# A grouped mixture-of-experts stage: its slots in an even order, small transposes in another PSUM bank, ScalarE's steps a split later

## The chip, the cores and the metric

The kernel runs on one core of one Trainium2 chip. The metric is the device time of one execution in microseconds. Every execution was profiled or timed on the same kind of core, and a time given for several runs is their median.

## The reference

Two layers of a decoder trunk run over 256 tokens of width 1024. Each has a token mixer (attention, a state-space scan and a short convolution) and a channel mixer. The channel mixer of the second layer, which concerns us, is a mixture of experts: each token goes to two of eight experts, each a SwiGLU with a hidden width of 3584.

```python
def moe_swiglu(h, w_router, w1, w3, w2):
    ...
    top_logits, top_idx = lax.top_k(logits, TOP_K)
    gates = jax.nn.softmax(top_logits, axis=-1)
    ...
    def expert_block(args):
        x_blk, e = args
        return swiglu(x_blk, w1[e], w3[e], w2[e])   # (silu(x @ w1) * (x @ w3)) @ w2
    ...
    y = jax.ops.segment_sum(yb * gate_buf[:, None].astype(yb.dtype), tok_buf, num_segments=n)
```

All is float32. The eight experts' weights are 3 x 1024 x 3584 numbers each, 352 MB in all, so the stage reads them at the rate at which the memory gives them and splits them for TensorE on the way.

## The kernel before, in words

TensorE multiplies in a format of fewer bits, so each float32 weight is split in two: ScalarE (ACT) casts a megabyte of weights, "hi" (line 1169, `stage_hi`), VectorE (DVE) subtracts it from the weights, "lo" (line 1806, `lo_ring`), and TensorE (PE) makes one product of both. Such a megabyte is a **slot**. SyncE (SP) loads it into a ring of six (`RING`), and a slot of the ring is free again when PE is done with the product six slots before (semaphore `st_used`).

The experts are sorted by size. The biggest is done first, alone, and a loop does the remaining ones at the end. Between them stands the **group**: 210 slots in an order that is written by `group()`. One expert with up to 256 rows ("B", big) is interleaved with four with up to 64 rows ("S", small). Each expert's hidden width is cut in chunks of 512 columns: 7 big chunks (`ch`) and 4 x 7 = 28 small chunks (`c`). A chunk takes six slots: w1 in two halves, w3 in two halves, w2 in two halves. `group()` puts a big slot and then as many small slots behind it as `behind` says; the six numbers of `behind` belong to the big chunk's six slots.

PE's product of a big slot is in lines 1898 to 1900, of a small one in lines 2226 to 2228. A small product puts the weights' hi part and lo part on 64 rows each, and the two halves are folded by a matmul with `fold`. The engines run their own small steps between slots, by three tables `GROUP_PE`, `GROUP_ACT`, `GROUP_DVE`, which say behind which slot's product, split or lo a step stands. The steps of a small chunk, in order of their dependence:

- ACT `s1` (line 1179) and `s3` (line 1184) copy the first and the third product (w1, w3) out of PSUM.
- PE `sT` (line 2355) folds and transposes both into PSUM; ACT `silu` (1189), DVE `act` (1813), ACT `hi` (1194), DVE `lo` (1817) make the activations for w2's product.

Those of a big chunk: ACT `bsilu` (1212), DVE `bact` (1825), PE `bT` (2363), ACT `bhi` (1218), DVE `blo` (1829), and DVE `bsum` (1841), which adds w2's product to a running sum. Then there are the one-off steps: `rows` gathers the tokens of the next small expert (PE line 2190, ACT 1087, DVE 1583), `raw` and `sum` fold a finished small expert's output (ACT 1201 and 1206, PE 2368), and `places` works out the addresses for the loop behind the group.

PSUM has eight banks. Bank 6 (`SUP`) holds a small chunk's first product, bank 7 (`SGATE`) its third. Each engine runs its own instructions strictly in order; a step that waits holds back all that stands behind it on its engine.

Of the kernel before, what the change touches and what calls it, by code (L numbers as in the profile page):

```python
# [6 lines left out]
ALU = mybir.AluOpType  # L7
# [7 lines left out]
P = 128  # L15
# [16 lines left out]
KT = D // P  # L32
# [105 lines left out]
def group():  # L138


    small = []
    for c in range(NSMALL * NCH):
        small += [("S", "w1", c, 0), ("S", "w1", c, 1), ("S", "w3", c, 0), ("S", "w3", c, 1)]
        if c:
            small += [("S", "w2", c - 1, 0), ("S", "w2", c - 1, 1)]
    small += [("S", "w2", NSMALL * NCH - 1, 0), ("S", "w2", NSMALL * NCH - 1, 1)]
    slots = []
    for ch in range(NCH):
        behind = [3, 1 if ch == 0 else 3, 6, 6, 3, 3] if ch < NCH - 1 else [6, 6, 6, 6, 2, 0]
# [21 lines left out]
def s_at(c):  # L171

    return max(AT["S", "w3", c, 1], AT["S", "w2", c - 1, 1] if c else 0)


def b_at(ch):
    return AT["B", "w3", ch, 1] + 3


def sum_at(j):  # L180
    return AT["S", "w2", NCH * j + NCH - 1, 1]
# [7 lines left out]
def half_order(ch):  # L189
# [7 lines left out]
                    *[(b_at(ch), ("bT", ch)) for ch in BS], *[(sum_at(j) + 3, ("sum", j)) for j in range(NSMALL - 1)],  # L197
                    (s_at(PLACES_C), ("places", 0)), (sum_at(NSMALL - 1), ("next", 0)),
                    (G_SLOTS, ("sum", NSMALL - 1)))
GROUP_ACT = steps_at((2, ("y0", 0)),  # L200
                     *[(AT["S", "w1", c, 1] + 2, ("s1", c)) for c in CS], *[(AT["S", "w3", c, 1] + 2, ("s3", c)) for c in CS],
                     *[(s_at(c) + lag(c), ("silu", c)) for c in CS], *[(s_at(NCH * j - 1) + 2, ("rows", j)) for j in range(1, NSMALL)],
                     *[(s_at(c) + lag(c) + 1, ("hi", c)) for c in CS],
                     *[(AT["B", "w1", ch, 1] + 2, ("bsilu", ch)) for ch in BS], *[(b_at(ch) + 2, ("bhi", ch)) for ch in BS],
                     *[(sum_at(j) + 2, ("raw", j)) for j in range(NSMALL - 1)],
# [4 lines left out]
                     *[(AT["B", "w3", ch, 1] + 2, ("bact", ch)) for ch in BS], *[(b_at(ch) + 2, ("blo", ch)) for ch in BS],  # L210
                     *[(AT["B", "w2", ch, 1] + 2, ("bsum", ch)) for ch in BS],
                     (14, ("gates", 0)), (50, ("back", 0)),
                     (s_at(PLACES_C - 2) + 2, ("select", 0)), (s_at(PLACES_C) + 2, ("places", 0)),
                     (G_SLOTS, ("next", 0)))
# [114 lines left out]
def build(nc, x, c, w_mod, b_mod, norm_mix_pre, norm_mix_post, norm_ffn_pre, norm_ffn_post,  # L329
# [68 lines left out]
    with ExitStack() as ctx:  # L398
# [500 lines left out]
        def _(act):  # L899
# [184 lines left out]

            def gathered_small(n):
                act.wait_ge(gx_done, n)
                nc.scalar.copy(sx[:, :, 0:SMALL], ps[:, SGATE, :].rearrange("p (k n) -> p k n", k=KT)).then_inc(gx_hi, 1)

# [27 lines left out]
            def expert(job, first):  # L1116
                def split(i):
                    split_of(job, i)

                def silu(ch):  # L1120
                    act.wait_ge(st_used, ahead(job) + (ND + slot_of("w1", ch) + 1))
                    if ch:
                        act.wait_ge(m_ac, job * NCH + ch)
                    nc.scalar.activation(m_silu[:], ps[:, UPB, :], ACT.Silu).then_inc(m_sl, 1)

                def transposed(ch):
                    act.wait_ge(m_tp, job * NCH + (ch + 1))
# [12 lines left out]
                for ch in range(1, NCH + 1):  # L1140
                    o = 4 if ch == 1 else 6 * ch - 2
                    split(o)
                    split(o + 1)
                    if first and ch == NCH - 1:
                        gathered_small(1)
                        gathered_big(2, xb_hi)
                    if ch < NCH:
                        split(o + 2)
                        split(o + 3)
                        silu(ch)  # L1150
                        transposed(ch - 1)
                        split(o + 4)
                        split(o + 5)
                    else:
                        transposed(ch - 1)
                        if first:
                            gathered_big(4, xe_hi)
                        else:
                            gathered_hi(job + 1)
# [5 lines left out]
            for g in range(G_SLOTS):  # L1165
# [4 lines left out]
                for step, c in GROUP_ACT.get(g, ()):  # L1170
# [14 lines left out]
                    elif step == "silu":  # L1185
                        act.wait_ge(s_tp, c + 1)
                        if c:
                            act.wait_ge(s_ac, c)
                        nc.scalar.activation(s_silu, ps[:, SUP, 0:FCH // 2], ACT.Silu).then_inc(s_sl, 1)
                    elif step == "hi":  # L1190
# [4 lines left out]
                    elif step == "rows":  # L1195
                        gathered_small(5 + c)
                    elif step == "raw":
# [36 lines left out]
        def _(dve):  # L1234
# [345 lines left out]

            def gathered_small(n):
                dve.wait_ge(gx_hi, n)
                nc.vector.tensor_tensor(sx[:, :, SMALL:], ps[:, SGATE, :].rearrange("p (k n) -> p k n", k=KT),
                                        raw(sx[:, :, 0:SMALL]), ALU.subtract).then_inc(gx_lo, 1)
# [160 lines left out]
            def expert(job, first):  # L1745
# [15 lines left out]
                for ch in range(1, NCH + 1):  # L1761
# [11 lines left out]
                    if first and ch == NCH - 1:  # L1773
                        gathered_small(1)
                        gathered_big(2, xb_hi, xb_lo)
# [27 lines left out]
            for g in range(G_SLOTS):  # L1803
# [4 lines left out]
                for step, c in GROUP_DVE.get(g, ()):  # L1808
                    if step == "act":
                        dve.wait_ge(s_sl, c + 1)  # L1810
                        if c:
                            dve.wait_ge(s_th, c)
                        nc.vector.tensor_tensor(s_act, s_silu, ps[:, SUP, FCH // 2:], ALU.mult)
                        nc.vector.drain().then_inc(s_ac, 1)
# [4 lines left out]
                    elif step == "rows":  # L1819
                        gathered_small(5 + c)  # L1820
                    elif step == "bact":
# [59 lines left out]
        def _(pe):  # L1881
# [303 lines left out]

            def gather_small(j):

                for kt in range(KT):
                    for t in range(TT):
                        last = mm(ps[:, SGATE, kt * SMALL:(kt + 1) * SMALL], h_tok[:, t, kt * P:(kt + 1) * P],  # L2190
                                  gsel[:, G_SMALL + j, t, 0:SMALL], start=(t == 0), stop=(t == TT - 1))
                last.then_inc(gx_done, 1)
# [37 lines left out]
            def expert(job, first=False):  # L2230
# [20 lines left out]
                for ch in range(NCH + 1):  # L2251
# [15 lines left out]
                    if first and ch == NCH - 2:  # L2267
                        pe.wait_ge(gsel_ready, 1)
                        gather_small(0)
                    if ch:  # L2270
# [24 lines left out]
            for g, (who, kind, c, h) in enumerate(GROUP):  # L2295
# [26 lines left out]
                elif kind != "w2":  # L2322
                    if kind == "w1" and h == 0:
                        if c:
                            pe.wait_ge(s_ac, c)
                        if c and c % NCH == 0:
                            pe.wait_ge(gx_lo, 5 + c // NCH)
                    if kind == "w3" and h == 0 and c == PLACES_C + 1:
                        pe.wait_ge(xidx_ready, 1)
                    bank = SUP if kind == "w1" else SGATE  # L2330
# [17 lines left out]
                for step, c in GROUP_PE.get(g, ()):  # L2348
                    if step == "sT":

                        pe.wait_ge(s_out, 2 * c + 2)
                        for b, part in enumerate((s_up, s_gate)):
                            for k in range(4):
                                at = b * (FCH // 2) + k * SMALL
                                last = mm(ps[:, SUP, at:at + SMALL], part[:, k * P:(k + 1) * P], fold[:], start=True, stop=True)  # L2355
                        last.then_inc(s_tp, 1)
                    elif step == "rows":
                        gather_small(c)
                    elif step == "bT":
# [5 lines left out]
                    elif step == "sum":  # L2365
# [4 lines left out]
                        last.then_inc(ssum_done, 1)  # L2370
                    elif step == "places":
                        places(1)
# [49 lines left out]
```

## Time and profile before

| what | value |
| --- | --- |
| median of three runs | 1795.31 us (1795.31, 1790.07, 1795.5) |
| the profiled execution's own time | 1791.45 us |
| its span | 1789.8 us |
| mean granted TensorE clock | 0.977 |
| HBM read | 492.84 MB, 281 GB/s over the span |
| the group's 210 slots | 850.76 to 1516.49 us |

How to read it: the span is the time from the first to the last instruction of the profiled execution. The busy times of the engines overlap. The granted clock is TensorE's, as a part of full speed. The group takes a little over a third of the span, and all its instructions stand in the rows below by line.

### The profile page before, as it was taken

To read this page: it belongs to the slowest core of one execution; us is meant where nothing else is said; L and a number is where in the kernel's file an instruction comes from. 1 tells how busy PE (TensorE), PEld (TensorE's weight loads), DVE (VectorE), ACT (ScalarE), POOL (GpSimd) and SP (SyncE) were. 2 spreads that over 40 slices of the span, in tenths; PEclk is the share of its full clock that TensorE was granted. 3 is DMA by queue.
4 is the path that set the end of the run, shared out by engine and by line. 5 is a ranking of instruction groups with operands and counts; after the bars stand their busy time and mean duration, and the time that the engine had idled before them with its cause. 6 is when DMAs were issued, how large, how long until landed. Compare 5 with 4: busy or idle time off the path is not lost.

```text
span 1789.8 us, 23460 instructions
## 1 busy us (share of the span) xinstructions
PE 1671.0 (93%) x8869; PEld 1372.4 (77%) x8869; DVE 1396.6 (78%) x1438; ACT 1017.1 (57%) x967; POOL 57.6 (3%) x84
## 2 busy tenths in 40 slices
PE   5999979999999899999999999999999999999996
PEld 5988868999898877778776766776677766788875
DVE  4887677888787775897687878877877887888877
ACT  1644533343453443766667667676766676667663
POOL 1000100000100001000000000000000000010120
PEclk9998999999998898999999999999999999999999
DMA  9545656888544563997899889889998999999993
GB/s 309 163 152 166 233 167 224 270 285 277 191 151 158 180 218 135 371 344 275 322 341 338 325 317 355 326 327 339 353 331 310 340 352 344 333 380 358 362 388 147
DMA packets 270304, 503.70 MB, mean 281 GB/s; under 512 B 12646, under 2 KB 113272, under 8 KB 270200
## 3 DMA queue, kind: packets, MB, share of 16 engines
q1 hardware_dynamic: 262736, 489.72, 77.5%
q0 software_dynamic: 3072, 11.01, 1.7%
q10 hardware_dynamic: 4392, 1.57, 0.4%
q8 instruction: 66, 1.08, 0.2%
q14 instruction: 38, 0.31, 0.1%
HBM read 492.84 MB, written 9.44 MB: 281 GB/s over the span
## 4 chain that ended last, share of the span: by engine, by line
issue 43%; PE 36%; DVE 12%; ACT 4%; POOL 1%; DMA 1%; ACTq 1%; DVEq 1%; POOLq 1%; SPq 0%
PE ps L1898 7%; PE ps L1900 7%; PE ps L1899 7%; DVE lo_ring L1806 7%; PE ps L2227 4%; PE ps L2226 4%; ACT stage_hi L1169 3%; PE ps L2355 3%; DVE lo_ring L1550 2%; DMA weight_ring<-in_moe_w_dram 1%; PE ps L2190 1%; ACT stage_hi L1099 1%; DVE xn L1841 1%; POOL rstd L828 1%; POOL y_back L892 0%
## 5 line engine op out<-in xcount | busy, mean ns | idle before, releaser
L1806 DVE TENSOR_TENSOR lo_ring<-weight_ring,stage_hi 128x2048 fp32r<-128x2048 f32 x210 | 473.8, 2288 | 124.0 <-ACT stage_hi L1169 123.3
L1169 ACT CAST stage_hi<-weight_ring 128x2048 fp32r<-128x2048 f32 x210 | 395.0, 1911 | 22.0 <-DMA weight_ring<-in_moe_w_dram 21.3
L1550 DVE TENSOR_TENSOR lo_ring<-weight_ring,stage_hi 128x2048 fp32r<-128x2048 f32 x126 | 283.7, 2287 | 40.9 <-ACT stage_hi L1099 40.2
L1099 ACT CAST stage_hi<-weight_ring 128x2048 fp32r<-128x2048 f32 x126 | 235.3, 1912 | 45.2 <-DMA weight_ring<-in_moe_w_dram 44.3
L1898 PE MATMUL ps<-h_hi,stage_hi 128*128 128x256 f32 x800 | 233.2, 291 | 8.9 <-DVE h_lo L1263 7.1
L1300 DVE TENSOR_TENSOR lo_ring<-weight_ring,stage_hi 128x2048 fp32r<-128x2048 f32 x81 | 184.9, 2292 | 69.0 <-ACT stage_hi L964 61.6
L1899 PE MATMUL ps<-h_lo,stage_hi 128*128 128x256 f32 x800 | 229.3, 287 | 0.0
L1900 PE MATMUL ps<-h_hi,lo_ring 128*128 128x256 f32 x800 | 229.0, 286 | 0.0
L964 ACT CAST stage_hi<-weight_ring 128x2048 fp32r<-128x2048 f32 x81 | 153.6, 1905 | 125.8 <-DMA weight_ring<-in_w_in_dram 63.5
L1898 PE MATMUL ps<-stage_hi,xe_hi 128*128 128x512 f32 x448 | 182.3, 407 | 8.3 <-DVE lo_ring L1550 6.9
L1899 PE MATMUL ps<-lo_ring,xe_hi 128*128 128x512 f32 x448 | 177.2, 396 | 0.0
L1900 PE MATMUL ps<-stage_hi,xe_lo 128*128 128x512 f32 x448 | 176.7, 394 | 0.0
L1314 DVE SCALAR_TENSOR_TENSOR macc<-weight_ring,c_act,macc 128x256 f32<-128x256 f32 x315 | 152.7, 485 | 24.2 <-issue 0.6
L2227 PE MATMUL ps<-lo_ring,sx 128*64 128x512 f32 x448 | 167.5, 394 | 0.0
L1898 PEld LDWEIGHTS ps<-h_hi,stage_hi 128*128 128x128 f32 x800 | 156.8, 196 | 11.7 <-issue 6.0
L2226 PE MATMUL ps<-stage_hi,sx 128*128 128x512 f32 x392 | 155.8, 397 | 2.2 <-DVE lo_ring L1806 2.2
L1899 PEld LDWEIGHTS ps<-h_lo,stage_hi 128*128 128x128 f32 x800 | 156.7, 196 | 0.1
L1900 PEld LDWEIGHTS ps<-h_hi,lo_ring 128*128 128x128 f32 x800 | 156.4, 196 | 0.0
L2226 PE MATMUL ps<-stage_hi,sa 128*128 128x512 f32 x216 | 89.5, 414 | 29.5 <-DVE lo_ring L1806 28.3
L1898 PE MATMUL ps<-stage_hi,a_hi 128*128 128x512 f32 x280 | 113.0, 404 | 2.4 <-DVE lo_ring L1550 1.8
L1900 PE MATMUL ps<-stage_hi,a_lo 128*128 128x512 f32 x280 | 111.0, 396 | 0.0
L1899 PE MATMUL ps<-lo_ring,a_hi 128*128 128x512 f32 x280 | 110.9, 396 | 0.0
(379 smaller groups left out, 2613.8 us busy)
## 6 DMA issues: line engine op xcount, KB each, us to landing
weight_ring<-in_moe_w_dram SPq DMA_DIRECT2D x336, 1024.0 KB, 7.3
weight_ring<-in_w_mod_dram SPq DMA_DIRECT2D x48, 1024.0 KB, 5.5
weight_ring<-in_w_in_dram SPq DMA_DIRECT2D x36, 1024.0 KB, 5.4
weight_ring<-in_ffn_w_dram SPq DMA_DIRECT2D x33, 1024.0 KB, 7.7
weight_ring<-in_w_out_dram SPq DMA_DIRECT2D x12, 1024.0 KB, 4.9
moe_rows<-y_moe POOLq DMA_DIRECT2D x6, 512.0 KB, 5.2
moe_rows<-y_e POOLq DMA_DIRECT2D x3, 512.0 KB, 8.5
x_tok<-in_x_dram SPq DMA_DIRECT2D x1, 1024.0 KB, 10.8
```

The source lines that it names most:

```text
L964: nc.scalar.copy(st_hi[k % STAGES][:], ring[:, n % RING, :]).then_inc(hi_ready, 1)
L1099: nc.scalar.copy(jst_hi[i % JSTAGES][:], ring[:, n % RING, :]).then_inc(hi_ready, 1)
L1169: nc.scalar.copy(jst_hi[g % JSTAGES][:], ring[:, n % RING, :]).then_inc(hi_ready, 1)
L1300: nc.vector.tensor_tensor(ring_lo[:, n % RING, :], ring[:, n % RING, :], raw(st_hi[k % STAGES][:]), ALU.subtract).then_inc(lo_ready, 1)
L1314: nc.vector.scalar_tensor_tensor(out=acc, in0=w[:, k, :], scalar=c_act[:, k:k + 1], in1=acc, op0=ALU.mult, op1=ALU.add)
L1550: nc.vector.tensor_tensor(ring_lo[:, n % RING, :], ring[:, n % RING, :], raw(jst_hi[i % JSTAGES][:]), ALU.subtract).then_inc(lo_ready, 1)
L1806: nc.vector.tensor_tensor(ring_lo[:, n % RING, :], ring[:, n % RING, :], raw(jst_hi[g % JSTAGES][:]), ALU.subtract).then_inc(lo_ready, 1)
L1898: mm(dst, lh, rh, start=start, stop=False)
L1899: mm(dst, lh, rl, start=False, stop=False)
L1900: return mm(dst, ll, rh, start=False, stop=stop)
L2226: mm(ps[:, bank, :], left, rh, start=start, stop=False)
L2227: last = mm(ps[0:SMALL, bank, :], left[:, 0:SMALL], rl, start=False, stop=False)
```

## The change

The first six big chunks get another `behind`, so that three to five small slots stand behind each big one; before, it was three behind some and six behind others. The folded transposes of a small chunk (`sT`) go from bank `SUP` to `SGATE`, the rows gather from `SGATE` to `SUP`, and with them PE's waits: for `act` in front of w3 instead of w1. ACT's `s1`, `s3`, `silu`, `hi`, `rows` and `bsilu` stand one slot later relative to the slots of their own chunk, `bT`, `bhi` and `blo` one slot earlier, `bsum` one later. `places` on PE goes from a step behind slot 169 to the start of slot 174.

```diff
-        behind = [3, 1 if ch == 0 else 3, 6, 6, 3, 3] if ch < NCH - 1 else [6, 6, 6, 6, 2, 0]
+        behind = [4, 2 if ch == 0 else 4, 3, 5, 4, 4] if ch < NCH - 1 else [6, 6, 6, 6, 2, 0]
...
 def b_at(ch):
-    return AT["B", "w3", ch, 1] + 3
+    return AT["B", "w3", ch, 1] + 2
...
-                    (s_at(PLACES_C), ("places", 0)), (sum_at(NSMALL - 1), ("next", 0)),
+                    (sum_at(NSMALL - 1), ("next", 0)),
...
-                     *[(AT["S", "w1", c, 1] + 2, ("s1", c)) for c in CS], *[(AT["S", "w3", c, 1] + 2, ("s3", c)) for c in CS],
-                     *[(s_at(c) + lag(c), ("silu", c)) for c in CS], *[(s_at(NCH * j - 1) + 2, ("rows", j)) for j in range(1, NSMALL)],
-                     *[(s_at(c) + lag(c) + 1, ("hi", c)) for c in CS],
-                     *[(AT["B", "w1", ch, 1] + 2, ("bsilu", ch)) for ch in BS], *[(b_at(ch) + 2, ("bhi", ch)) for ch in BS],
+                     *[(AT["S", "w3", c, 0] + 2, ("s1", c)) for c in CS], *[(AT["S", "w3", c, 1] + 2 + (c < LAST_C), ("s3", c)) for c in CS],
+                     *[(s_at(c) + lag(c) + (c < LAST_C), ("silu", c)) for c in CS], *[(s_at(NCH * j - 1) + 3, ("rows", j)) for j in range(1, NSMALL)],
+                     *[(s_at(c) + lag(c) + 1 + (c < LAST_C), ("hi", c)) for c in CS],
+                     *[(AT["B", "w3", ch, 0] + 2, ("bsilu", ch)) for ch in BS], *[(b_at(ch) + 2, ("bhi", ch)) for ch in BS],
...
-                     *[(AT["B", "w2", ch, 1] + 2, ("bsum", ch)) for ch in BS],
+                     *[(AT["B", "w2", ch, 1] + 3, ("bsum", ch)) for ch in BS],
...
-                     (s_at(PLACES_C - 2) + 2, ("select", 0)), (s_at(PLACES_C) + 2, ("places", 0)),
+                     (s_at(PLACES_C - 2) + 2, ("select", 0)), (AT["S", "w3", PLACES_C + 1, 0], ("places", 0)),
...
-                        nc.scalar.activation(s_silu, ps[:, SUP, 0:FCH // 2], ACT.Silu).then_inc(s_sl, 1)
+                        nc.scalar.activation(s_silu, ps[:, SGATE, 0:FCH // 2], ACT.Silu).then_inc(s_sl, 1)
...
                     if kind == "w1" and h == 0:
+                        if c and c % NCH == 0:
+                            pe.wait_ge(gx_lo, 5 + c // NCH)
+                    if kind == "w3" and h == 0:
                         if c:
                             pe.wait_ge(s_ac, c)
-                        if c and c % NCH == 0:
-                            pe.wait_ge(gx_lo, 5 + c // NCH)
-                    if kind == "w3" and h == 0 and c == PLACES_C + 1:
-                        pe.wait_ge(xidx_ready, 1)
+                        if c == PLACES_C + 1:
+                            places(1)
+                            pe.wait_ge(xidx_ready, 1)
...
-                                last = mm(ps[:, SUP, at:at + SMALL], part[:, k * P:(k + 1) * P], fold[:], start=True, stop=True)
+                                last = mm(ps[:, SGATE, at:at + SMALL], part[:, k * P:(k + 1) * P], fold[:], start=True, stop=True)
...
-                        gather_small(c)
+                        gather_small(c, SUP)
```

Where `places`, `rows` and the transposes are named on ACT and DVE, they follow the same two banks. The order of instructions at three places, first of before and then of the change:

On ACT, in the second big chunk (ch 1), from the first split behind a small chunk's s3: L1169 is a slot's split, L1189 silu, L1194 hi, L1179 s1, L1184 s3, L1218 bhi. Before:

```order
L1184 COPY gate_row<-ps 128x512
L1169 CAST stage_hi<-weight_ring 128x2048 x2
L1189 ACTIVATE m_silu<-ps 128x256
L1169 CAST stage_hi<-weight_ring 128x2048
L1194 CAST sa<-m_silu 128x4x64
L1169 CAST stage_hi<-weight_ring 128x2048 x2
L1179 COPY gate_row<-ps 128x512
L1169 CAST stage_hi<-weight_ring 128x2048
L1218 CAST a_hi<-ps 128x512 x2
L1169 CAST stage_hi<-weight_ring 128x2048
```

And in the change:

```order
L1184 COPY gate_row<-ps 128x512
L1169 CAST stage_hi<-weight_ring 128x2048 x3
L1189 ACTIVATE m_silu<-ps 128x256
L1218 CAST a_hi<-ps 128x512 x2
L1169 CAST stage_hi<-weight_ring 128x2048
L1194 CAST sa<-m_silu 128x4x64
L1169 CAST stage_hi<-weight_ring 128x2048
L1179 COPY gate_row<-ps 128x512
```

The big chunk's bhi, which stood behind hi and the next s1, now stands behind silu and in front of a split and of hi.

On DVE, at the same place: L1806 is a slot's lo, L1813 act, L1817 the activations' lo, L1825 bact, L1829 blo. Before:

```order
L1806 TENSOR_TENSOR lo_ring<-weight_ring,stage_hi 128x2048 x6
L1813 TENSOR_TENSOR m_silu<-m_silu,ps 128x256
L1806 TENSOR_TENSOR lo_ring<-weight_ring,stage_hi 128x2048
L1817 TENSOR_TENSOR sa<-m_silu,sa 128x4x64
L1825 TENSOR_TENSOR m_act<-m_act,ps 128x512 x2
L1806 TENSOR_TENSOR lo_ring<-weight_ring,stage_hi 128x2048 x3
L1829 TENSOR_TENSOR a_lo<-ps,a_hi 128x512 x2
L1806 TENSOR_TENSOR lo_ring<-weight_ring,stage_hi 128x2048 x2
```

And in the change:

```order
L1806 TENSOR_TENSOR lo_ring<-weight_ring,stage_hi 128x2048 x6
L1825 TENSOR_TENSOR m_act<-m_act,ps 128x512 x2
L1806 TENSOR_TENSOR lo_ring<-weight_ring,stage_hi 128x2048
L1813 TENSOR_TENSOR m_silu<-m_silu,ps 128x256
L1806 TENSOR_TENSOR lo_ring<-weight_ring,stage_hi 128x2048
L1817 TENSOR_TENSOR sa<-m_silu,sa 128x4x64
L1829 TENSOR_TENSOR a_lo<-ps,a_hi 128x512 x2
L1806 TENSOR_TENSOR lo_ring<-weight_ring,stage_hi 128x2048 x4
```

The activations' lo and blo, which had three slots' lo's between them, now follow each other with none.

On PE, at the second of the three rows gathers behind the one ahead of the group (L2355, after the change L2357, is sT, L2190 the gather). Before:

```order
L2227 MATMUL ps<-lo_ring,sa 64x512
L2355 MATMUL ps<-fold,gate_row 128x64 x8
L2190 MATMUL ps<-y_moe,h_tok 128x64 x16
L1898 MATMUL ps<-stage_hi,a_hi 128x512
L1899 MATMUL ps<-lo_ring,a_hi 128x512
```

And in the change:

```order
L2227 MATMUL ps<-lo_ring,sa 64x512
L2357 MATMUL ps<-fold,gate_row 128x64 x8
L2190 MATMUL ps<-y_moe,h_tok 128x64 x16
L2226 MATMUL ps<-stage_hi,sx 128x512
L2227 MATMUL ps<-lo_ring,sx 64x512
```

What follows the gather was a big product (L1898) and is now the first product of the small chunk whose rows (`sx`) were gathered.

## Rows read from the trace of the kernel before

**Rows 1.** The page: the engines' busy time over the span.

```profile
PE 1671.0 (93%) x8869; PEld 1372.4 (77%) x8869; DVE 1396.6 (78%) x1438; ACT 1017.1 (57%) x967; POOL 57.6 (3%) x84
```

**Rows 2.** Windows: group, plain and last chunk; after POOL stand PEclk, DMA share, GB/s.

```profile
850.76:1516.49 665.73, 632.38 (x2977) 470.38 (x2977) 523.79 (x341) 456.06 (x363) 3.24 (x5) 1.00 0.92 335
...
1225.39:1317.46 92.07, 87.59 (x411) 65.37 (x410) 74.36 (x45) 63.81 (x50) 0.00 (x0) 1.00 0.94 339
...
1415.88:1516.49 100.61, 95.05 (x449) 70.01 (x449) 76.93 (x47) 70.46 (x58) 0.00 (x0) 1.00 0.96 352
```

**Rows 3.** Waits between 843 and 1515 us: total us, times, longest.

```profile
DVE lo_ring L1806 <- ACT stage_hi L1169: 123.3, 76, 4.3
ACT gate_row L1179 <- PE ps L2228: 76.1, 27, 4.6
...
PE ps L2226 <- DVE lo_ring L1806: 30.4, 29, 1.6
```

**Rows 4.** Timeline of PE: start, duration, and in brackets the idle time before.

```profile
1081.23 1.89 PE L2355 MATMUL ps<-fold,gate_row 128*128 128x64 f32 x16
1082.93 0.48 PE L1898 MATMUL ps<-stage_hi,xe_hi 128*128 128x512 f32 x1
...
1088.56 0.40 PE L2226 MATMUL ps<-stage_hi,sx 128*128 128x512 f32 x1
...
1090.42 0.39 PE L2226 MATMUL ps<-stage_hi,sx 128*128 128x512 f32 x1
...
1249.16 0.49 PE L2226 MATMUL ps<-stage_hi,sa 128*128 128x512 f32 x1 [1.59 <-DVE lo_ring L1806]
...
1267.13 0.49 PE L2226 MATMUL ps<-stage_hi,sa 128*128 128x512 f32 x1 [1.12 <-DVE lo_ring L1806]
...
1269.33 0.50 PE L2226 MATMUL ps<-stage_hi,sa 128*128 128x512 f32 x1
...
1284.28 1.03 PE L2363 MATMUL ps<-ident,m_act 128*128 128x128 f32 x8
...
1290.66 0.50 PE L2226 MATMUL ps<-stage_hi,sa 128*128 128x512 f32 x1 [1.29 <-DVE lo_ring L1806]
```

**Rows 5.** Timeline of ACT in the plain chunk.

```profile
1243.91 1.08 ACT L1212 ACTIVATE m_act<-ps 128x512 f32<-128x512 f32 x2 [3.23 <-PE ps L1900]
...
1262.36 0.59 ACT L1179 COPY gate_row<-ps 128x512 f32<-128x512 f32 x1 [3.21 <-PE ps L2228]
...
1273.20 0.38 ACT L1189 ACTIVATE m_silu<-ps 128x256 f32<-128x256 f32 x1 [0.96 <-PE ps L2355]
...
1284.97 1.08 ACT L1218 CAST a_hi<-ps 128x512 fp32r<-128x512 f32 x2
1285.93 1.92 ACT L1169 CAST stage_hi<-weight_ring 128x2048 fp32r<-128x2048 f32 x1
```

**Rows 6.** Timeline of DVE in the plain chunk.

```profile
1246.81 6.78 DVE L1806 TENSOR_TENSOR lo_ring<-weight_ring,stage_hi 128x2048 fp32r<-128x2048 f32 x3 [3.42 <-ACT stage_hi L1169]
...
1287.13 1.28 DVE L1829 TENSOR_TENSOR a_lo<-ps,a_hi 128x512 fp32r<-128x512 f32 x2
...
1310.73 2.35 DVE L1841 TENSOR_TENSOR xn<-ps,xn 128x1024 f32<-128x1024 f32 x2
```

**Rows 7.** The rows gather on PE's timeline, then two lines' durations (ns, min/median/max).

```profile
1175.09 3.74 PE L2190 MATMUL ps<-y_moe,h_tok 128*128 128x64 f32 x32
...
L1087 ACT CAST sx<-ps x4: 585/586/587, 814.9 to 1348.7; 128x512 fp32r<-128x512 f32 x4
...
L1583 DVE TENSOR_TENSOR sx<-ps,sx x4: 684/691/694, 817.6 to 1349.3; 128x512 fp32r<-128x512 f32 x4
```

**Rows 8.** PE's timeline outside the group at two idles, and a window behind one.

```profile
1521.18 0.50 PE L1898 MATMUL ps<-stage_hi,xe_hi 128*128 128x512 f32 x1 [2.85 <-DVE lo_ring L1550]
...
1726.08 0.50 PE L1898 MATMUL ps<-stage_hi,a_hi 128*128 128x512 f32 x1 [1.75 <-DVE lo_ring L1550]
...
1726.60:1730.00 3.40, 3.40 (x9) 2.64 (x9) 2.29 (x2) 2.67 (x2) 0.00 (x0) 0.51 1.05 387
```

More of the change, by code:

```diff
@@ L1083, in gathered_hi, with gathered_small @@
                                    ps[:, banks[g], :].rearrange("p (k n) -> p k n", k=4)).then_inc(xh_ready, 1)
-            def gathered_small(n):
+            def gathered_small(n, bank):
                 act.wait_ge(gx_done, n)
-                nc.scalar.copy(sx[:, :, 0:SMALL], ps[:, SGATE, :].rearrange("p (k n) -> p k n", k=KT)).then_inc(gx_hi, 1)
+                nc.scalar.copy(sx[:, :, 0:SMALL], ps[:, bank, :].rearrange("p (k n) -> p k n", k=KT)).then_inc(gx_hi, 1)
             def gathered_big(n, x_hi):
@@ L1144, in expert @@
                     if first and ch == NCH - 1:
-                        gathered_small(1)
+                        gathered_small(1, SGATE)
                         gathered_big(2, xb_hi)
@@ L1195, in _ @@
                     elif step == "rows":
-                        gathered_small(5 + c)
+                        gathered_small(5 + c, SUP)
                     elif step == "raw":
@@ L1579, in gathered_lo, with gathered_small @@
                                             raw(xe_hi[:, 4 * g:4 * g + 4, :]), ALU.subtract).then_inc(xl_ready, 1)
-            def gathered_small(n):
+            def gathered_small(n, bank):
                 dve.wait_ge(gx_hi, n)
-                nc.vector.tensor_tensor(sx[:, :, SMALL:], ps[:, SGATE, :].rearrange("p (k n) -> p k n", k=KT),
+                nc.vector.tensor_tensor(sx[:, :, SMALL:], ps[:, bank, :].rearrange("p (k n) -> p k n", k=KT),
                                         raw(sx[:, :, 0:SMALL]), ALU.subtract).then_inc(gx_lo, 1)
@@ L1773, in expert @@
                     if first and ch == NCH - 1:
-                        gathered_small(1)
+                        gathered_small(1, SGATE)
                         gathered_big(2, xb_hi, xb_lo)
@@ L1812, in _ @@
                             dve.wait_ge(s_th, c)
-                        nc.vector.tensor_tensor(s_act, s_silu, ps[:, SUP, FCH // 2:], ALU.mult)
+                        nc.vector.tensor_tensor(s_act, s_silu, ps[:, SGATE, FCH // 2:], ALU.mult)
                         nc.vector.drain().then_inc(s_ac, 1)
@@ L1819, in _ @@
                     elif step == "rows":
-                        gathered_small(5 + c)
+                        gathered_small(5 + c, SUP)
                     elif step == "bact":
@@ L2184, in places, with gather_small @@
                 last.then_inc(pos_ready, 1)
-            def gather_small(j):
+            def gather_small(j, bank):
                 for kt in range(KT):
                     for t in range(TT):
-                        last = mm(ps[:, SGATE, kt * SMALL:(kt + 1) * SMALL], h_tok[:, t, kt * P:(kt + 1) * P],
+                        last = mm(ps[:, bank, kt * SMALL:(kt + 1) * SMALL], h_tok[:, t, kt * P:(kt + 1) * P],
                                   gsel[:, G_SMALL + j, t, 0:SMALL], start=(t == 0), stop=(t == TT - 1))
@@ L2268, in expert @@
                         pe.wait_ge(gsel_ready, 1)
-                        gather_small(0)
+                        gather_small(0, SGATE)
                     if ch:
@@ L2370, in _ @@
                         last.then_inc(ssum_done, 1)
-                    elif step == "places":
-                        places(1)
                     elif step == "next":
```

## The prediction

> **What bounds the kernel now.** I read the page, then the group's seven big chunks as windows, then the waits over the group, and last the timelines of PE, ACT and DVE over one plain chunk. On the page PE is busy 93% of the span, DVE 78%, ACT 57% [rows 1]. The reader is to see that PE is the bound, and that only what keeps it idle, or lengthens its own work, can change the time. The group's 210 slots lie between 850.76 and 1516.49 and take 665.73 us, at a granted clock of 1.00 and with a DMA share of 0.92 (0.94 in the plain chunk) [rows 2]. The change touches nothing outside it, so the rest of the program is taken as it was.
>
> In the group the waits name two chains [rows 3]. DVE waits 123.3 us for ACT's split, and PE waits 30.4 us for DVE's lo. ACT itself is held by PE: 76.1 us in front of the first product's copy (s1, L1179). So one loop binds: a product ends, ACT copies it, splits the next megabyte, DVE makes its lo, PE goes on.
>
> From start to start a small product takes 1.86 us (1088.56 to 1090.42), a big one 5.63, the folded transposes (sT) 1.70, and bT 1.03 by its row [rows 4]. In the plain chunk (92.07 us) 24 small products, 6 big ones, 4 sT and one bT make 44.6 + 33.8 + 6.8 + 1.0 = 86.2, so about 5.9 to 6.1 us are lost, at four places. ACT's bsilu waits 3.23 for a big product while splits stand behind it [rows 5], DVE idles 3.42 [rows 6], and PE idles 1.59 [rows 4]: with the restart 1.9 lost. s1 waits 3.21 [rows 5] and PE idles 1.12, and a second slot starts late: 2.20 between 1267.13 and 1269.33 instead of 1.86 [rows 4]; 1.7 lost. Around bT and bhi PE idles 1.29 before 1290.66 [rows 4], with slots before it late: 1.9. The big sum of 2.35 on DVE [rows 6] holds a lo: 0.6. A product that starts after a stall also takes 0.34 longer (the same 2.20 against 1.86): I add 0.33 to each new stall.
>
> **The change part by part.** *Even order.* Each big product now stands behind three to five small ones, and s1, s3, silu, hi and bsilu on ACT come a split later. No instruction is added or removed. In a plain chunk ACT's s1 is no longer met before its product is done, bsilu stands two slots behind its product, and bsum a slot later. I take those three losses (1.7, 1.9, 0.6) as gone. The work that hides them is the big product now queued on PE; without that cover they stay.
>
> *The bT place.* Here I walked the new order with the durations of rows 4 to 6, time 0 being the end of the second half of the big w3. PE: product 1.86, sT to 3.6, product to 5.4, first half of bT 5.9, all of it 6.4, then two products to 10.1. ACT's split of 1.9 for the first w3 is done by then, silu (0.38) at 4.1; now bhi stands in front of the next split, waits for bT at 5.9 and ends at 7.0; split to 8.8, and only then hi, taken at 0.4 as silu, to 9.2. DVE in its order has lo of the activations first, which waits for that hi: 9.6; blo (1.28) 10.9; the lo of the weights (2.29) 13.2. PE wants these at 10.1: idle 3.1, restart 0.33, and the next big product 0.35 late: 3.8 lost, where 1.9 were lost before. What is late is DVE, queued behind a wait for ACT, which is queued behind PE. Bounds: if ACT's splits run ahead enough, 1.9 as now; at worst 3.8 and the clock below. I take 3.8, since each link is a row. So a plain chunk loses 3.8 instead of the 1.7 + 1.9 + 0.6 + 1.9 = 6.1 that I counted: -2.3, in chunks 1 to 5: **-11.5**.
>
> *The last chunk* keeps its order of slots but gets the later steps. Its 100.61 us [rows 2] hold about 9.3 of loss, of which three places are the same as above; by the same walk 3.7 stay: **-5.6**.
>
> *First chunk.* sT of small chunk 0 now comes with s3 behind split 7, and PE stands 3.65 instead of 1.9; against it the gains above: **+0.9** (bounds -2.4 and +1.9).
>
> *Banks.* The folded transposes go into SGATE, so PE's wait for DVE's act moves from the next w1 to the next w3, two small products (3.7) later. The chain behind sT, silu (0.38), a split it stands behind (1.92) and act, taken as long as silu, is about 3.1 with its hand-offs, so some 0.6 of slack stays: nothing. The rows gather goes to SUP: its 3.74 us [rows 7] stood ahead of a big product, and now w1 of the next small chunk follows directly. That w1 waits for ACT's 0.586 and DVE's 0.691 [rows 7] plus hand-offs: 1.45 idle and 0.33, three times: **+5.3** (bounds 0, if the next product were big, and 6.0).
>
> *Sums of a small expert.* The fold's matmuls and their copy were spread over slots around a big product. Walked through: sum 0 +1.8; sum 1 stands behind a big product, its copy holds a split, so a lo is 1.4 late, and the big sum of 2.35 then makes the next 2.45 late: with restarts and 0.9 for the raw copy, +5.3; sum 2 falls into the bT stall, -2.0. Together **+5.1** (bounds -2 and +7).
>
> *Places.* PE now does its part at the start of slot 174, and DVE, after its lo of that slot, waits until PE arrives; its next lo's are queued behind that wait. Two lo's of 2.29 stand between PE and its next products: 4.4, less 0.5 for the old place: **+3.9** (bounds 0 and 4.4).
>
> Sum without clock: -11.5 - 5.6 + 0.9 + 5.3 + 5.1 + 3.9 = **-1.9**.
>
> *The clock.* Today PE's longest idle in the plain chunk is 1.59 [rows 4] and the clock stays at 1.00. But outside the group, idles of 1.75 and 2.85 stand in front of 1726.08 and 1521.18, and in the window behind the first the granted clock is 0.51 for 3.4 us [rows 8], the lower of its two levels. That stretch costs 3.4 x 0.49 = 1.67; about 0.35 of it comes back, since a slower PE finds the next lo ready: 1.3. The walk makes some eight idles above 1.75 that the group has not now: five bT places (3.1), sT of chunk 0 (3.65), sum 1 (2.45), places (2.3). Bounds 0 and 8 x 1.67 = 13.4. I take five of the eight at 1.3, **+6.5**, because the idles' lengths are sums of many links and a chain shorter by 1 us leaves half of them near the edge between 1.59 and 1.75. The Trainium skill, "TensorE: Matmul & The Clock Gate", in its section on how HAM oscillation bites in real kernels, says that a kernel whose PE waits between bursts falls to the low clock at each wait and pays again and again what others pay once. By that rule all eight would be paid, and the sum would be +11.5 instead of +4.6; the trace's two rows agree with it, at two places.
>
> Total: -1.9 + 6.5 = +4.6. The profiled execution took 1791.45, 3.9 below the median of its three runs (1795.31) and inside their spread; +4.6 gives **1796**.
>
> **The rivals.** (1) *The order does what it is meant to do, and ACT and DVE run ahead at bT.* Then the bT place costs 1.9, as now: 6 x 1.9 = -11.4 more, and one clock drop of 1.3 at the three places left: -1.9 - 11.4 + 1.3 = -12, about **1779**. For it: ACT is busy 57% only [rows 1]. Against it: DVE's order puts lo of the activations ahead of blo and of the split, whatever ACT has spare. (2) *The idles come, the clock holds.* -1.9: **1789.5**. Speaks for it the 1.00 of all windows in the group; against it rows 8. (3) *Slower: the clock falls at every one of the eight places.* Then -1.9 + 13.4 = +11.5: **1803**. It is slower than measurable from five full drops (5 x 1.67 = 8.4, +6.5). For it: every idle above 1.6 behind 843 us is followed by the low clock [rows 8]; against it: their lengths here are worked out, not seen. (4) *The one-off terms are covered after all* (rows, sums, places: 14.3), clock as forecast less three drops: -1.9 - 14.3 + 2.6 = -13.6: **1778**. Against it: what covered the rows gather was the big product, and it is gone.
>
> **How the numbers follow.** Forecast (some drops, +1 to +9) 0.45; rival 3 0.25; rival 2 0.15; rivals 1 and 4 together 0.15. A measurement tells 0.3%, 5.4 us, from no change. Rivals 1 and 4, with a twentieth of rival 2, are the faster ones, and I add some for gains that I took too small: 0.20. Rival 3 is slower in most of its weight, and the forecast's upper end too: 0.33. The rest, 0.47, is no change. The range goes from 1784, which leaves out rivals 1 and 4, to 1804, just beyond rival 3: about 2 in 10 stay outside.
>
> **What would show it.** Right: plain chunks near 90 us; in each, no wait of ACT for L1179 and L1212 that holds PE, but one idle of PE near 3 us in the third small product behind the bT matmuls, released by DVE's L1806, with DVE idle before its L1817 released by ACT; windows of 3 us at a clock near 0.5 behind these; rows gathers followed by a PE idle of 1.4; a DVE idle in front of the places. Wrong: chunk windows below 88 (rival 1), clock 1.00 everywhere (rival 2), or a new wait of PE for DVE's act in front of w3.

## The result, and the profile after

The changed kernel takes 1807.74 us (median of five runs, 1802.47 to 1814.52), the kernel before 1791.19 (five runs, 1790.07 to 1795.5): ratio 1.0091, 95% interval 1.0058 to 1.0123. It is slower, by 16.5 us, where 4.6 us were forecast. The profiled execution has a span of 1809.3 us at a granted clock of 0.963 (before 1789.8 and 0.977).

The windows over the group after the change, answering to [rows 2] (the group, then the first, the plain and the last chunk):

```profile
853.46:1536.92 683.46, 646.73 (x2977) 485.95 (x2977) 527.45 (x341) 462.18 (x363) 4.45 (x5) 0.97 0.90 327
...
853.46:947.91 94.45, 86.70 (x379) 65.45 (x378) 68.79 (x50) 58.00 (x45) 0.57 (x1) 0.93 0.85 302
...
1243.92:1336.01 92.09, 89.06 (x411) 67.63 (x410) 75.00 (x46) 63.08 (x49) 0.00 (x0) 0.96 0.90 327
...
1437.13:1536.92 99.79, 97.38 (x449) 72.48 (x449) 76.52 (x46) 70.30 (x58) 0.00 (x0) 0.97 0.93 343
```

The group is 683.46 - 665.73 = 17.7 us longer, of 19.5 for the whole span, so it holds nearly all of the change. The same 2977 matmuls keep PE busy for 646.73 us instead of 632.38: 14.4 us of the 17.7 are matmuls that run longer, and only 3.4 are idle time. The clock of the group is 0.97, where it was 1.00. The plain chunk is as long as before (92.09 against 92.07) with less idle and a lower clock.

The waits between 843 and 1530 us, answering to [rows 3]:

```profile
ACT stage_hi L1169 <- DMA weight_ring<-in_moe_w_dram: 114.2, 121, 3.7
DVE lo_ring L1806 <- ACT stage_hi L1169: 62.7, 64, 5.9
DVE m_silu L1813 <- ACT m_silu L1189: 48.6, 26, 6.4
...
DVE sa L1817 <- ACT sa L1194: 15.5, 10, 3.8
ACT a_hi L1218 <- PE ps L2365: 13.7, 7, 3.5
...
ACT gate_row L1179 <- PE ps L2228: 8.3, 3, 4.2
```

The loop that bound before is gone: ACT's wait in front of s1 fell from 76.1 to 8.3 us. New are bhi waiting for bT (L1218, 13.7 us; 0.7 before), DVE's activations' lo waiting for hi (L1817; no wait before) and act waiting for silu (L1813, 48.6; 2.8 before). And the splits now wait for their loads: 114.2 us, where it was 21.3.

The timelines of ACT, DVE and PE at the bT place of the plain chunk:

```profile
1296.08 1.08 ACT L1218 CAST a_hi<-ps 128x512 fp32r<-128x512 f32 x2 [2.02 <-PE ps L2365]
1297.04 1.92 ACT L1169 CAST stage_hi<-weight_ring 128x2048 fp32r<-128x2048 f32 x1
1298.85 0.41 ACT L1194 CAST sa<-m_silu 128x256 fp32r<-128x256 f32 x1
```

```profile
1299.29 0.42 DVE L1817 TENSOR_TENSOR sa<-m_silu,sa 128x256 fp32r<-128x256 f32 x1 [2.36 <-ACT sa L1194]
1299.64 1.28 DVE L1829 TENSOR_TENSOR a_lo<-ps,a_hi 128x512 fp32r<-128x512 f32 x2
1300.84 13.29 DVE L1806 TENSOR_TENSOR lo_ring<-weight_ring,stage_hi 128x2048 fp32r<-128x2048 f32 x6
```

```profile
871.26 3.67 PE L2357 MATMUL ps<-fold,gate_row 128*128 128x64 f32 x16 [4.88 <-ACT gate_row L1184]
...
1027.59 0.47 PE L2226 MATMUL ps<-stage_hi,sx 128*128 128x512 f32 x1 [1.49 <-DVE sx L1583]
...
1241.81 0.49 PE L2226 MATMUL ps<-stage_hi,sa 128*128 128x512 f32 x1 [2.36 <-DVE lo_ring L1806]
...
1303.17 0.80 PE L2226 MATMUL ps<-stage_hi,sx 128*128 128x512 f32 x1 [3.03 <-DVE lo_ring L1806]
...
1366.79 0.47 PE L2226 MATMUL ps<-stage_hi,sx 128*128 128x512 f32 x1 [1.49 <-DVE sx L1583]
```

This is the walked lock link by link: bT, bhi, split, hi, lo, blo, lo, and PE idle for 3.03 us (forecast 3.1). A rows gather idles 1.49 (forecast 1.45). And the windows behind four of these idles, with PEclk as the third number from the end:

```profile
871.26:879.20 7.94, 7.94 (x27) 6.97 (x28) 3.69 (x4) 4.23 (x5) 0.00 (x0) 0.51 0.53 196
1303.17:1309.20 6.03, 6.03 (x14) 4.36 (x15) 6.03 (x3) 4.19 (x4) 0.00 (x0) 0.50 0.61 202
...
1027.60:1031.00 3.40, 3.40 (x15) 2.37 (x16) 3.40 (x3) 3.40 (x4) 0.00 (x0) 1.00 0.08 11
...
1366.80:1371.00 4.20, 4.20 (x12) 2.76 (x13) 4.08 (x5) 4.20 (x6) 0.00 (x0) 0.59 0.07 23
```

The low stretch lasts 6 us behind the 3.03 us idle at 1303.17 and 8 us behind the 4.88 us one, where 3.4 had been taken from [rows 8]. Behind the idle of 3.03 in front of 1107.44 it is gone after 3.8 us:

```profile
1107.44:1111.20 3.76, 3.76 (x10) 2.58 (x11) 3.76 (x2) 2.23 (x3) 0.00 (x0) 0.55 0.69 252
1111.20:1114.00 2.80, 2.80 (x14) 2.25 (x13) 2.80 (x3) 2.80 (x3) 0.00 (x0) 1.00 0.59 179
```

### The profile page after: what moved, and what is told of

Its sections match the earlier page's. It is cut to its first block, busy times and chain, and to the rows that moved or that the text cites. A ratio compares the mean times of both kernels' runs of the same rounds, so it can differ in the third digit from the quotient of the medians.

```text
span 1809.3 us, 23462 instructions
## 1 busy us (share of the span) xinstructions
PE 1689.1 (93%) x8869; PEld 1392.0 (77%) x8869; DVE 1400.2 (77%) x1438; ACT 1023.2 (57%) x967; POOL 59.0 (3%) x84
## 4 chain that ended last, share of the span: by engine, by line
issue 42%; PE 42%; DVE 7%; DMA 3%; ACT 2%; POOL 1%; ACTq 1%; POOLq 1%; DVEq 1%; SPq 0%
PE ps L1898 8%; PE ps L1900 8%; PE ps L1899 8%; PE ps L2227 6%; PE ps L2226 6%; DVE lo_ring L1806 3%; DMA weight_ring<-in_moe_w_dram 3%; PE ps L2357 2%; DVE lo_ring L1550 2%; ACT stage_hi L1169 1%; PE ps L2190 1%; ACT stage_hi L1099 1%; POOL rstd L828 1%; PE ps L2228 1%; POOL y_back L892 0%
## 5 line engine op out<-in xcount | busy, mean ns | idle before, releaser
L1806 DVE TENSOR_TENSOR lo_ring<-weight_ring,stage_hi 128x2048 fp32r<-128x2048 f32 x210 | 474.7, 2287 | 66.4 <-ACT stage_hi L1169 62.7
L1169 ACT CAST stage_hi<-weight_ring 128x2048 fp32r<-128x2048 f32 x210 | 398.8, 1910 | 115.4 <-DMA weight_ring<-in_moe_w_dram 114.2
L1898 PE MATMUL ps<-h_hi,stage_hi 128*128 128x256 f32 x800 | 234.7, 293 | 7.4 <-DVE h_lo L1263 5.6
L1898 PE MATMUL ps<-stage_hi,xe_hi 128*128 128x512 f32 x448 | 183.4, 409 | 10.5 <-DVE lo_ring L1550 7.4
L2226 PE MATMUL ps<-stage_hi,sx 128*128 128x512 f32 x392 | 161.0, 411 | 20.9 <-DVE lo_ring L1806 15.9
L2227 PE MATMUL ps<-lo_ring,sx 128*64 128x512 f32 x448 | 172.2, 405 | 0.0
L1898 PEld LDWEIGHTS ps<-h_hi,stage_hi 128*128 128x128 f32 x800 | 158.3, 198 | 9.9 <-issue 4.9
L2226 PEld LDWEIGHTS ps<-stage_hi,sx 128*128 128x128 f32 x392 | 75.4, 192 | 62.6 <-DVE lo_ring L1806 23.0
L1898 PE MATMUL ps<-stage_hi,a_hi 128*128 128x512 f32 x280 | 114.2, 408 | 3.1 <-DVE lo_ring L1550 1.7
L1898 PEld LDWEIGHTS ps<-stage_hi,xe_hi 128*128 128x128 f32 x448 | 85.4, 191 | 35.3 <-DVE lo_ring L1550 7.5
```

The costliest lines, as they stand in the source:

```text
L1169: nc.scalar.copy(jst_hi[g % JSTAGES][:], ring[:, n % RING, :]).then_inc(hi_ready, 1)
L1806: nc.vector.tensor_tensor(ring_lo[:, n % RING, :], ring[:, n % RING, :], raw(jst_hi[g % JSTAGES][:]), ALU.subtract).then_inc(lo_ready, 1)
L1898: mm(dst, lh, rh, start=start, stop=False)
L2226: mm(ps[:, bank, :], left, rh, start=start, stop=False)
L2227: last = mm(ps[0:SMALL, bank, :], left[:, 0:SMALL], rl, start=False, stop=False)
```

## The experiments

Theory 1: the low clock behind the new stalls is most of what the sum missed. Theory 2, its rival: the order and its stalls are, and the clock weighs little. Ratios are to the kernel before on the same chip; "group" is the length of the 210 slots in the profiled execution (before 665.7, after 683.5). "Clock loss" is PE's busy time times what the clock lacked to 1.00, summed over windows of 2 us within the group: 19.6 us after the change, none before. Lines of the diffs are cut off where they go on unchanged.

**Filling the idle time at bT.** Dead products on PE, 13 at `AT["B", "w3", ch, 1] + 5` for chunks 0 to 5; the stall itself stays.

```diff
+                for _ in range(FILL.get(g, 0)):
+                    mm(ps[:, 2, :], xe_hi[:, 0, :], xe_hi[:, 0:4, :].rearrange("p k n -> p (k n)"), start=True, stop=True)
                 pe.wait_ge(lo_ready, GD + g + 1)
```

> The changed kernel, with 13 dead products of 512 columns on PE in its idle time at the bT place of the first six big chunks (3.03 us is the idle there; they go to a bank that is rewritten later, and nothing of the computation changes). Theory 1 (the clock): the low clock behind these idles is most of what the sum missed, some 2.6 us at each of five or six places. Filled, the clock stays at 1.00 there, and the group gets 11 to 14 us shorter although not a single stall is removed: about 1795. Theory 2 (the order itself): the loss is the stalls and the later loads, and the clock is a side effect of little weight: within 3 us of the changed kernel's 1807.7.

1810.43 us, ratio 1.0093 (1.0061 to 1.0125); group 679.9. The clock loss fell by 9.6 us, the group by 3.6, the time not measurably, as theory 2 had it. Theory 1's 11 to 14 us were too high. Part of the gain was lost to the fill itself: in chunk 5 the idle is shorter than 13 products (104.05 us instead of 101.12), and two rows gathers with 1.49 us of idle that had kept the clock in the changed kernel lost it here.

**bhi and blo one slot later.**

```diff
-[(b_at(ch) + 2, ("bhi", ch)) for ch in BS]
+[(b_at(ch) + (3 if ch < NCH - 1 else 2), ("bhi", ch)) for ch in BS]
```

The same for `blo`.

> The changed kernel with bhi and blo one slot later (the first six big chunks), so that ACT's hi no longer stands behind bhi and its wait for PE's bT. Theory 1: the idle of 3.03 us at the bT place falls below 1.6, the clock stays up, and each of chunks 0 to 5 gets 4 to 5 us shorter: 24 to 28 us in all, about 1782. Theory 2 (the lock only moves to the next slot, since blo still stands ahead of a lo that PE wants): the idle stays near 3 us one product later, with the low clock behind it: within 5 us of 1807.7.

1791.97 us, ratio 0.9999 (0.9977 to 1.0021); group 662.56. All of the change's loss is gone with two steps moved by a slot; the idle at bT is 0.94 us, one product later. The lock and what follows from it is 20.9 us of the group, less than the 24 to 28 that theory 1 gave.

**The first sT behind a big product.**

```diff
-GROUP_PE = steps_at(*[(s_at(c), ("sT", c)) for c in CS],
+GROUP_PE = steps_at(*[(s_at(c) + (c == 0), ("sT", c)) for c in CS],
```

> The changed kernel with the first small chunk's sT one slot later, behind the big product of slot 5 (5.6 us). Theory 1: the idle of 4.88 us at 871.26 is covered, and the 8 us of low clock behind it (4 us of loss) vanish: chunk 0 goes from 94.5 to about 86, and the time to about 1799.5. Theory 2 (chunk 0 is held by its loads): the same idle shows in front of w3 of the next small chunk, which waits for act: less than 3 us gained.

1805.3 us, ratio 1.0061 (1.0039 to 1.0083); group 679.46. Chunk 0 fell from 94.45 to 88.11, not to 86: the timeline shows no idle before sT, and a smaller one two small products later. The group fell by only 4.0, since a rows gather in chunk 1 now lost the clock (that chunk is 2.4 longer), and the two kernels' intervals overlap.

```profile
870.43 1.96 PE L2357 MATMUL ps<-fold,gate_row 128*128 128x64 f32 x16
875.73 0.50 PE L2226 MATMUL ps<-stage_hi,sx 128*128 128x512 f32 x1 [1.43 <-DVE lo_ring L1806]
```

**Only the banks exchanged**, with the order and the steps of before (`behind`, `b_at` and the three tables as they were, but places, on PE and DVE, at the start of the small w3).

```diff
-        behind = [4, 2 if ch == 0 else 4, 3, 5, 4, 4] if ch < NCH - 1 else [6, 6, 6, 6, 2, 0]
+        behind = [3, 1 if ch == 0 else 3, 6, 6, 3, 3] if ch < NCH - 1 else [6, 6, 6, 6, 2, 0]
```

> The kernel before with only the banks exchanged (sT in the third product's bank, rows gather in the first's, PE's wait for act in front of w3, places at the start of a slot); the order of slots and the steps of before. If the banks and waits are free by themselves, as the prediction has it, the chunks are as before, with 2 to 4 us more where places stand: 1791 to 1796. If the moved wait or bank carries the loss, 1800 or more.

1792.99 us, ratio 1.0008 (0.999 to 1.0026); group 668.4. The banks and the moved wait are free in the time, as forecast. Of the 2.7 us in the group, 1.8 lie in chunk 0, where the clock now fell behind an idle of 1.60, and 1.0 in the last two, where places stand.

**The even order and the banks with the steps of before** (the changed `behind`; `b_at` and ACT's and DVE's tables as before).

```diff
-    return AT["B", "w3", ch, 1] + 2
+    return AT["B", "w3", ch, 1] + 3
...
-                     *[(AT["S", "w3", c, 0] + 2, ("s1", c)) for c in CS],
+                     *[(AT["S", "w1", c, 1] + 2, ("s1", c)) for c in CS],
```

The other steps of ACT and DVE go back in the same way.

> The changed order of slots and the changed banks, with the steps of before (s1, s3, silu, hi, bsilu, bhi a split earlier, bT a slot later). If the steps' places make the lock at bT, no idle near 3 us and little low clock show, and the loss is that of before plus rows and sums: 1788 to 1797. If the even order itself makes it, the low clock and the 3 us idles stay and the time is 1800 or more.

1810.52 us, ratio 1.0114 (1.0089 to 1.0139); group 684.85. Half of what was expected came: the steps do make the lock, since no idle of 3 us shows at the bT places and the clock loss is 8.2 us. Yet it is as slow, with idles of 1.1 to 1.8 us in front of the second w1 and the first w2 product of most big chunks. With the steps of before, the even order loses as much as the lock did.

**Filling also ahead of the first sT**, 20 products there and 13 at bT in chunks 0 to 4.

> The changed kernel with dead products in PE's idle time at the bT place of chunks 0 to 4 (13 each) and ahead of the first sT (20, where the idle is 4.88 us). No stall is removed. If the low clock costs what its rows show (19.6 us of it in the group, 4 behind the first sT and 2 to 2.9 at each bT), the group falls from 683.5 to about 671, unless stalls that passed without a drop now get one, as two rows gathers did with the first fill: then 675.

1799.84 us, ratio 1.0054 (1.0035 to 1.0074); group 676.4, 7.1 less for 11.5 us less clock loss. Not 671: behind two rows gathers and sum 1 the clock fell now. The time's interval still touches the changed kernel's.

**Three places mended**: bhi and blo, the first sT, and PE's places ahead of slot 173.

```diff
+                if g == AT["S", "w3", PLACES_C + 1, 0] - 1:
+                    pe.wait_ge(s_ac, PLACES_C + 1)
+                    places(1)
```

> The changed kernel with three places mended at once: bhi and blo one slot later, the first sT behind the big product of slot 5, and PE's part of places ahead of the big product of slot 173, so that DVE need not wait for it. If the three losses stand side by side, what each took off adds: the group goes from 662.6 (bhi and blo alone) by 5 to 6 in chunk 0 and by 4 to 6 around places, to about 652, and the time to 1780, 0.7% faster than the kernel before. If they share their cover, so that PE meets the loads instead (ACT waits 114 us for loads in the changed kernel), the group stays above 658 and the time within 0.3% of before.

1779.53 us, ratio 0.9939 (0.9922 to 0.9957); group 655.9. The losses stand side by side in the main. Of the 6.7 us that the group fell below bhi and blo alone, 6.4 lie in chunk 0 and 1.6 in the last two, around places; chunk 3 got 2.4 longer, where the low clock behind a rows gather lasts longer.

**Also rows and sums.** PE's `rows` stands two slots earlier, behind a wait for ACT's s1 of the small chunk whose bank it takes, ACT's one slot earlier, DVE's ahead of act; ACT's `sum` one slot later.

```diff
-*[(s_at(NCH * j - 1), ("rows", j)) for j in range(1, NSMALL)],
+*[(s_at(NCH * j - 1) - 2, ("rows", j)) for j in range(1, NSMALL)],
...
-                     *[(sum_at(j) + 5, ("sum", j)) for j in range(NSMALL - 1)],
+                     *[(sum_at(j) + 6, ("sum", j)) for j in range(NSMALL - 1)],
```

> The kernel with the three places mended, and two more: the rows gather two slots earlier, so that a product or two and sT stand between it and the first product that needs its rows, and ACT's copy of the sum behind one more split. If the prediction's terms for rows (1.5 idle and a drop each) and sums (sum 1: 5.3) are of the right size, the group gets 8 to 12 us shorter than with the three alone, to about 642, and the time 1770. If they are covered by what binds next (loads), 2 us or less.

1769.77 us, ratio 0.9875 (0.9844 to 0.9906), the fastest of all and faster than both kernels. Its group:

```profile
853.90:1495.34 641.44, 626.68 (x2977) 472.29 (x2977) 527.81 (x341) 463.03 (x363) 4.44 (x5) 1.00 0.96 348
```

The clock is 1.00 again and PE idles 14.8 us. Rows and sums gave 14.4 us, more than the 8 to 12 expected, since drops of the clock went with them.

**The lock put back alone** into this kernel (`bhi` and `blo` again at `b_at(ch) + 2`), unfilled and filled.

> The last kernel (first sT, places, rows and sums mended) with the lock at bT put back: bhi and blo again one slot earlier, so that ACT's hi stands behind bhi. It is then the only long stall of the group, 3.03 us of idle at six places. The stall alone is worth 3.7 us a place against 1.3 that stay without it: six times 2.4, +14. If the low clock behind it costs another 2 us a place: +26 in all, a group of about 667 and 1795. If the clock costs nothing: 656 and 1784.

> The same with the lock, and 13 dead products on PE in the idle time of the six places: the stalls stay and the clock should not fall. By the clock's price of 2 us a place: 656 for the group, about 1784, and 11 us shorter than the lock unfilled. If the clock costs nothing, the same as unfilled, within 3 us.

Unfilled 1783.87 us, ratio 0.9962 (0.9936 to 0.9988); filled 1782.76, ratio 0.9942 (0.9922 to 0.9963). The groups:

```profile
849.45:1507.62 658.17, 633.88 (x2977) 477.05 (x2977) 527.25 (x341) 462.19 (x363) 4.45 (x5) 0.99 0.94 339
```

```profile
852.51:1508.27 655.76, 645.75 (x3055) 486.42 (x3055) 527.14 (x341) 462.13 (x363) 4.45 (x5) 1.00 0.94 340
```

The stalls with the fill cost 655.76 - 641.44 = 14.3 us, where 14.4 had been worked out. That the two agree is partly luck, since the fill has a price of its own: 1.9 us in chunk 5, where it is longer than the stall (96.03 instead of 94.12), and 0.9 in chunk 3, where the clock had held without it. Without these the stalls cost 11.5. The clock adds 2.4 in the group, or 5.2 with the fill's own price added back, not 11; the two times can't be told apart. In chunk 2, where the clock does fall, the stall costs 91.81 - 89.61 = 2.2 us and the clock another 94.21 - 91.81 = 2.4, but it did not fall at every place (last section).

**The last chunk laid even.**

```diff
-        behind = [4, 2 if ch == 0 else 4, 3, 5, 4, 4] if ch < NCH - 1 else [6, 6, 6, 6, 2, 0]
+        behind = [4, 2 if ch == 0 else 4, 3, 5, 4, 4] if ch < NCH - 1 else [5, 5, 5, 5, 6, 0]
```

> The kernel with all mended, and the last chunk's small slots laid even too, 5, 5, 5, 5, 6 and 0 behind its six big ones instead of 6, 6, 6, 6, 2 and 0. What stays in the last chunk are products that start 2.2 to 2.9 us apart where DVE's lo of 2.29 sets the pace in runs of six small slots. If that is what the last chunk's missing gain went to, it gets 2 to 4 us shorter (from 97.6); if something else holds it, no change.

1772.73 us, ratio 0.9878 (0.9832 to 0.9923); the last chunk 102.63 instead of 97.56. With the last sT in both counts, the work up to slot 206 is 1.6 us shorter, less than the 2 to 4 expected from DVE's pace; then the last small chunk's sT has no big product behind it, PE waits 5 us for its activations, and the low clock behind that costs 1.7:

```profile
1489.18 0.77 PE L2226 MATMUL ps<-stage_hi,sa 128*128 128x512 f32 x1 [5.01 <-DVE sa L1817]
```

In the window ahead of this wait PE is busy for 83.82 of 85.50 us and the DMA share, the number before the last, is 1.00. Neither leaves room for the rest of the 2 to 4:

```profile
1398.50:1484.00 85.50, 83.82 (x400) 62.35 (x399) 70.61 (x41) 63.27 (x49) 0.00 (x0) 1.00 1.00 367
```

**What the two theories are worth.** Neither holds as it was put. Each fill left the stalls and gave back 2.4 to 7.1 us of the group, and the clock's share of the 13.1 us that the sum missed is 2.5 to 6.5 (next section): more than little, and not most of it.

## Why the prediction was wrong

The forecast was no measurable change, at 1796, and it was 0.91% slower, past the upper end of the range; rival 3 (1803), slower, was the nearest. The mechanism was right: the stalls at s1 and bsilu vanish, the bT lock appears link by link, rows, sums and places lose their cover, and the clock falls. The sizes were wrong: the group is 17.7 us longer where 4.6 were forecast, and three terms of the sum hold most of the 13.1 us between, the clock's, the first chunk's and the last chunk's. That rival 3 came near is partly luck: its clock term of 13.4 is close to what was lost, but its -1.9 for all the rest is not, since 17.7 less the clock's 9 to 13 leaves 5 to 9.

- *The clock* was priced too low. Its term was five drops of 1.3 us, 6.5. All eight idles that the walk named came (sum 1 at 2.36, places at 2.34, the bT of chunk 0 at 2.00), and behind seven of them the clock fell, and behind one rows gather of 1.49 besides: eight low stretches in the group. None of the eight lay near the edge between 1.59 and 1.75, for which only five had been taken. The price came from one row of 3.4 us; four of the stretches are of that length, four last 6 to 10. The 2977 matmuls, which take 626.68 us at a clock of 1.00 in the kernel with all mended, take 646.73 here, 20.0 more, and that is the clock loss; the 14.4 above are less because the later steps alone make them shorter. Not all of it is lost time: the fills removed 9.6, 11.5 and 8.1 us of clock loss and gained 3.6, 7.1 and 2.4 in the group, 45%, and some 65% if the too long fill in chunk 5 (2.9 and 1.9) and the 0.9 in chunk 3 are added back. That a slow PE lets ACT and DVE catch up would explain the rest; no run shows it alone. So the clock's net price is an estimate, 9 to 13 us: 2.5 to 6.5 more than forecast.
- *The first chunk*, +0.9 forecast, +7.6 measured. The idle before sT was 4.88 instead of 3.65. ACT's s3 (L1184) stands behind split 7, and splits 6 and 7 wait 2.83 and 0.77 for their loads; the load of slot 7 begins only when PE is done with slot 1. I had counted the split, not its load:

```profile
866.15 1.90 ACT L1169 CAST stage_hi<-weight_ring 128x2048 fp32r<-128x2048 f32 x1 [2.83 <-DMA weight_ring<-in_moe_w_dram]
868.82 1.90 ACT L1169 CAST stage_hi<-weight_ring 128x2048 fp32r<-128x2048 f32 x1 [0.77 <-DMA weight_ring<-in_moe_w_dram]
870.63 0.58 ACT L1184 COPY gate_row<-ps 128x512 f32<-128x512 f32 x1
```

With the idle filled, the chunk is still 4.3 longer than before, 3.4 more than forecast.

- *The last chunk*, -5.6 forecast, -0.8 measured, and -3.1 in the kernel with the second fill, where the low stretch behind places lay ahead of it: 2.5 short without the clock. ACT's three waits did go, but the sum had no term for what binds next. In the run of six small slots behind 1465 products start 1.9 to 2.5 us apart where 1.86 was possible. DVE's lo of 2.29, to which the last run's expectation put it, holds only some of them: DVE idles for ACT, ACT for its load, and the DMA share is 1.02 (the window, then rows of DVE and ACT):

```profile
1465.50:1479.00 13.50, 12.72 (x55) 7.92 (x54) 11.70 (x7) 11.16 (x9) 0.00 (x0) 1.00 1.02 381
...
1476.93 2.29 DVE L1806 TENSOR_TENSOR lo_ring<-weight_ring,stage_hi 128x2048 fp32r<-128x2048 f32 x1 [0.40 <-ACT stage_hi L1169]
...
1474.99 1.91 ACT L1169 CAST stage_hi<-weight_ring 128x2048 fp32r<-128x2048 f32 x1 [0.78 <-DMA weight_ring<-in_moe_w_dram]
```

How much of the 2.5 is the loads' no run shows.

- *The plain chunk*, -2.3 forecast, 0.0 measured. With the clock held by the first fill it is 90.54, -1.5. The idle at bT was as walked, 3.03 for 3.1; where the 0.8 went is not shown.
- *Rows, sums and places* were right in kind: rows and sums were forecast at 10.4, and mending them gave 14.4 together with some 6 us of clock loss. Places came out smaller: 3.9 was forecast, and mending them gave 1.6 in the last two chunks.
- *Banks* were free, as forecast.
- The rule of the Trainium skill, "TensorE: Matmul & The Clock Gate", on HAM oscillation (HAM is its name for the unit that sets the clock), which stood beside rival 3, came nearer than the weight I gave it: PE fell to the low clock behind seven of the eight idles named. In the kernel that the section describes each stretch of matmuls is shorter than the wait for the next load, though; here some 40 us and more lie between the idles, and that such idles pay as well was my reading of it.

What stays open: how much of the 17.7 us is the clock to within 4 us, since each fill also changed which other stalls lost it; of the first chunk's 3.4 us beyond the forecast only 1.2, the longer idle, is accounted for; and no run has the old order of slots with the mended steps, so what the even order itself is worth is not shown.

## What to carry to other kernels

Where engines work in order through tables of steps, look for a step that waits on an engine in front of one that feeds the same engine: bhi ahead of hi cost 21 us of the group, and moving it a slot gave it back. Spreading work evenly takes cover away from one-off steps, so walk each of them again, with the load behind each split. When one wait is taken away, ask what binds next: here the splits met their loads. A new stall on TensorE is priced twice, as idle time and as the matmuls behind it, and the busy time of the same count of matmuls, against a kernel with the same steps at full clock, shows the second part.

## What the runs showed of the hardware

The clock followed the idle's length only loosely. In the changed kernel it fell behind seven of the group's eight idles above 1.75 us and behind one of the seven between 1.1 and 1.5. But in the kernel with the lock alone, two idles of 3.03 us, in front of 1094.62 and 1191.10, were followed by these windows:

```profile
1094.62:1100.20 5.58, 5.58 (x13) 3.99 (x14) 5.58 (x3) 3.74 (x4) 0.00 (x0) 0.50 0.65 217
1191.10:1196.70 5.60, 5.51 (x23) 3.98 (x24) 5.60 (x3) 5.44 (x5) 0.00 (x0) 1.00 0.82 293
```

The same code, the same idle, and the clock at its lower level once and at its upper once. In the changed kernel 1.49 us of idle kept it at 1027.59 and lost it at 1366.79, and 2.36 us kept it at 1241.81 (1.00 in the 4.2 us behind). 1.60 us kept it in the kernel before at 870.87 (1.00 from 872 to 882) and lost it at 874.42 with only the banks exchanged (0.50 from 878 to 880). The Trainium skill, "TensorE: Matmul & The Clock Gate", says in its Part 1 on the HAM clock gate that the gate is not in step with the program, so that the point at which the clock changes varies from run to run; it speaks of the clock's rise at a kernel's start. The rows here show the like of its fall, between two places of one execution.
